# Expert layers of a two-layer decoder step: scatter products summed in PSUM, tokens gathered from unnormed rows, and part of one weight chunk loaded earlier

**Profiler page.** The page is one execution under the profiler, slowest core; times in us unless marked ns, Lnnn a source line. Parts: engine busy times, 40 slices in busy tenths (PEclk is TensorE's granted clock), DMA queues, the critical chain, the costliest instruction groups (busy, mean ns, idle before and its releaser), DMA issues.

```text
span 1584.9 us, 24014 instructions
## 1 busy us (share of the span) xinstructions
PE 1509.3 (95%) x9279; PEld 852.7 (54%) x9279; DVE 617.2 (39%) x1433; ACT 444.1 (28%) x1246; POOL 132.4 (8%) x286
## 2 busy tenths in 40 slices
PE   9999989999999898899999999999999999898897
PEld 6877777533333333334977877766543333333332
DVE  4589993322222122123633444554421323122123
ACT  3488872211111111112243142231311211111112
POOL 1222231100000000001001202230000000000000
PEclk9999999999999999999999999999999999999999
DMA  9668778799999999999634957697999999999996
GB/s 343 223 213 274 244 226 363 240 423 427 426 423 428 427 425 427 428 424 400 233 140 148 344 176 248 179 272 291 355 425 425 425 426 425 428 426 426 428 424 264
DMA packets 112621, 542.37 MB, mean 342 GB/s; under 512 B 9452, under 2 KB 34228, under 8 KB 80242
## 3 DMA queue, kind: packets, MB, share of 16 engines
q1 hardware_dynamic: 95414, 485.20, 76.1%
q0 software_dynamic: 16800, 55.53, 11.6%
q10 hardware_dynamic: 316, 0.37, 0.1%
HBM read 524.81 MB, written 16.45 MB: 342 GB/s over the span
## 4 chain that ended last, share of the span: by engine, by line
PE 60%; DMA 22%; DVE 10%; ACT 5%; issue 2%; POOL 1%; SPq 0%; DVEq 0%; ACTq 0%; POOLq 0%
PE bank L1152 19%; DMA ring<-in_moe_w_gate_up 11%; PE bank L1174 10%; DMA arena<-in_moe_w_gate_up 8%; PE bank L1557 6%; PE bank L1486 3%; PE bank L1459 3%; PE bank L965 3%; PE bank L1577 3%; PE bank L1137 2%; DMA arena<-sample_queries 2%; PE bank L1852 2%; PE bank L1163 2%; DVE arena L2754 1%; ACT arena L2230 1%
## 5 line engine op out<-in xcount | busy, mean ns | idle before, releaser
L1152 PE MATMUL bank<-ring,arena 128*64 128x512 f32 x1536 | 342.9, 599 | 26.8 <-DMA ring<-in_moe_w_gate_up 26.8
L1152 PEld LDWEIGHTS bank<-ring,arena 128*64 128x64 f32 x1536 | 113.7, 138 | 251.4 <-issue 246.2
L1557 PE MATMUL bank<-hT,ring 128*128 128x264 f32 x928 | 221.3, 390 | 0.2
L2589 DVE TENSOR_TENSOR arena<-arena,bank 128x512 f32<-128x512 f32 x32 | 34.3, 1073 | 419.8 <-ACT arena L1980 419.8
L1557 PEld LDWEIGHTS bank<-hT,ring 128*128 128x128 f32 x928 | 170.9, 190 | 32.1 <-issue 3.2
L1174 PE MATMUL bank<-ring,arena 128*32 128x512 f32 x1536 | 170.9, 594 | 1.9 <-DMA ring<-in_moe_w_down 0.6
L1980 ACT ACTIVATE arena<-bank 128x512 f32<-128x512 f32 x32 | 19.1, 597 | 431.4 <-PE bank L1152 431.4
L1152 PE MATMUL bank<-arena 128*64 128x512 f32 x512 | 116.8, 608 | 12.5 <-DMA arena<-in_moe_w_gate_up 12.5
L2530 DVE SCALAR_TENSOR_TENSOR arena<-arena 128x1024 f32<-128x1024 f32 x30 | 38.5, 1284 | 179.5 <-ACT arena L1991 179.5
L1174 PEld LDWEIGHTS bank<-ring,arena 128*32 128x32 f32 x1536 | 49.2, 110 | 105.8 <-issue 99.5
L2520 DVE TENSOR_TENSOR X<-X,bank 128x512 f32<-128x512 f32 x128 | 80.5, 681 | 42.4 <-PE bank L1163 42.4
(11 more groups left out here) (389 smaller groups left out, 1736.0 us busy)
## 6 DMA issues: line engine op xcount, KB each, us to landing
ring<-in_moe_w_gate_up SPq DMA_DIRECT2D x56, 2048.0 KB, 25.1
ring<-in_moe_w_gate_up SPq DMA_DIRECT2D x76, 1024.0 KB, 17.6
ring<-in_moe_w_down SPq DMA_DIRECT2D x32, 2048.0 KB, 24.3
arena<-in_moe_w_gate_up SPq DMA_DIRECT2D x28, 2048.0 KB, 23.0
ring<-in_attn_qkv SPq DMA_DIRECT2D x18, 2048.0 KB, 11.9
ring<-in_moe_w_down SPq DMA_DIRECT2D x32, 1024.0 KB, 23.9
arena<-in_moe_w_down SPq DMA_DIRECT2D x12, 2048.0 KB, 26.9
ring<-in_ssm_in_proj SPq DMA_DIRECT2D x10, 2048.0 KB, 14.7
```

What stands on the lines that cost most here:

```text
L1152: mm = pe.matmul(bank[j][e * SLOTS:(e + 1) * SLOTS, :], Xg[:, 4 * half + k, 2 * (p % 2) + e, :], weights(2 * half + e, p, kept_used)[:, k, ...
L1557: mm = pe.matmul(bank[i % 2][:, 0:T], wv[:, k, (i % 4) * P:(i % 4 + 1) * P], hT[:, k, :], start=(n == 0), stop=(n == DT - 1))
```

**Timings so far.**

| what | before |
|---|---|
| time, median of three | 1591.06 us |
| profiled execution: time, span | 1586.9 us, 1584.9 us |
| TensorE busy | 1509.3 us (95%) |
| VectorE busy | 617.2 us (39%) |
| ScalarE busy | 444.1 us (28%) |
| DMA moved | 542.37 MB, mean 342 GB/s |
| granted TensorE clock, mean | 0.993 |
| L1152, gate and up, from `ring` / from `arena` | 342.9 us x1536 / 116.8 us x512 |
| L2520, scatter results added to `X` | 80.5 us x128, 681 ns each |

**Computes.**

```python
def hier_moe(t, w_route_group, w_route_expert, w_gate_up, w_down):
    # t is the normed input, (264, 1024)
    grp = jnp.argmax(g_logits, axis=-1)                      # one of 4 groups
    top_v, top_i = lax.top_k(e_prob, TOP_K_INNER)            # 2 of its 8 experts
    ...
    for g in range(N_EXPERT_GROUPS):
        gu = jnp.einsum('td,edf->tef', t, w_gate_up[g])      # 1024 -> 512 gate, 512 up
        act = silu(gu[..., :512]) * gu[..., 512:] * combine[:, g, :, None]
        out = out + jnp.einsum('tef,efd->td', act, w_down[g])
    return out                                               # added to the residual
```

**Change tried.** The products of the scatter accumulate in four banks of PSUM (4, 5, 6, 7) over all pairs of a layer, and VectorE adds the four banks to `X` once, at the end. The gather reads `X` itself, and the norm's factor goes into a second matrix `Pr = Pm * rstd`; `xn_e` is gone, and ScalarE copies the second half of the residual rows to `X` before it norms the sample rows. The gather's results move to banks 2 and 3, which the transposes of `Cm` and the down products also use, so TensorE waits there for VectorE. The samples' sum is multiplied (L1242) before the second half of the last pair's gate and up. The room left by `xn_e` holds 12 KB of each 16 KB row of chunk 21 (1.5 MB), loaded ahead once per layer; `kept[0]` is asked for earlier and `kept[1]` later. The residual sum goes to `xT` and no longer to `hT`. GpSimd's area for DMA descriptors is 4 KB.

```diff
+PART = 3072
...
-                    if half is not None:
+                    if q is None and c == KEPT - 2:
+                        if half:
+                            sp.sem_inc(done, 16)
+                            return
+                        part = slice(0, CH - PART)
+                    elif half is not None:
...
                         sp.dma_start(late[1], before[:, CH // 2:CH]).then_inc(s_aux, 16)
-                sp.wait_ge(s_oc, DT * (l + 1))
-                sp.dma_start(kept[1], fixed[:, CH // 2:CH]).then_inc(s_xld, 16)
+                        sp.dma_start(kept[0], fixed[:, 0:CH // 2]).then_inc(s_aux, 16)
+                        if l == 0:
+                            sp.wait_ge(s_g, XT_TILES)
+                        else:
+                            sp.wait_ge(kvst, kv_stores(NGRP))
+                        sp.dma_start(part_21, gu[bass.ds(7, 1), 1].rearrange("o p n -> (o p) n")[:, CH - PART:CH]).then_inc(s_aux, 16)
                 sp.wait_ge(s_ot, 8 * l + 6)
                 sp.wait_ge(m_ex, 3 * l + 1)
-                sp.dma_start(kept[0], fixed[:, 0:CH // 2]).then_inc(s_aux, 16)
+                sp.dma_start(kept[1], fixed[:, CH // 2:CH]).then_inc(s_xld, 16)
...
+                def channels(t, d):
+                    q, k = d // 4, d % 4
+                    return X[:, t, 512 * q:512 * q + 512].rearrange("r (p k) -> r k p", k=4)[:, k, :]
...
-                    out = bank[4 + i % 2][:, 0:16 * FREE].rearrange("p (d e t s) -> p d e t s", d=2, e=4, t=TILES)
+                    out = bank[2 + i % 2][:, 0:16 * FREE].rearrange("p (d e t s) -> p d e t s", d=2, e=4, t=TILES)
...
-                            mm = pe.matmul(out[:, c, :, t, :], xn_e[:, t, d * P:(d + 1) * P], Pm[:, t, :, :],
+                            mm = pe.matmul(out[:, c, :, t, :], channels(t, d), Pr[:, t, :, :],
                                            start=True, stop=True)
...
-                def scatter(t, q, b):
+                def scatter(t, q, first=False, last=False):
...
-                    pe.matmul(bank[b][:, :], CmT[r, :], ysl[r, q, :], start=True, stop=True).then_inc(s.sc, 1)
+                    mm = pe.matmul(bank[SUM_BANK[t][q]][:, :], CmT[r, :], ysl[r, q, :], start=first, stop=last)
+                    if last:
+                        mm.then_inc(s.sc, 1)
...
+                        if h == 1 and last:
+                            pe.wait_ge(s.ys, it * 4 + p + 2)
+                            for q in range(2):
+                                samples_so_far(q)
...
                         if h == 1 and not last:
                             scatter_second_half()
+                        if h == 1 and not last:
+                            pe.wait_ge(s.xg, it * 8 + 4 * f + 5)
+                            gather(2)
+                            pe.wait_ge(s.xg, it * 8 + 4 * f + 6)
+                        elif at_end:
+                            pe.wait_ge(s.ys, it * 4 + p + 4)
                         pe.wait_ge(s.cm, it * 4 + p + 1)
                         transpose(bank[3][:, 0:P], Cm[:, h, :, :, :].rearrange("p t e s -> p (t e s)")).then_inc(s.tp, 1)
 
                         if h == 1 and not last:
-                            for i in range(2, 4):
-                                pe.wait_ge(s.xg, it * 8 + 4 * f + 3 + i)
-                                gather(i)
-                        if at_end:
-                            samples_so_far(1)
+                            pe.wait_ge(s.cpt, it * 4 + p + 2)
+                            gather(3)
+                            pe.wait_ge(s.xg, it * 8 + 4 * f + 7)
...
+                residual_rows(l, 1)
                 act.wait_ge(m_ge, 3 * l + 1)
-                act.wait_ge(s_ot, 8 * l + 6)
-                for t in (2, 0, 1):
-                    r = ROWS[t]
-                    for q in range(2):
-                        rows = xn_e[0:r, t, :] if t < 2 else xn_s[0:r, :]
...
+                for q in range(2):
+                    ins = act.activation(xn_s[0:NS, 512 * q:512 * q + 512].rearrange("r (k p) -> r k p", k=4),
...
-                residual_rows(l, 1)
...
                     ins.then_inc(s.peq, 1)
+                    v.wait_ge(s.peq, n * 2 + 1)
+                    v.tensor_tensor(Pr[:, :, :, :], Pm[:, :, :, :],
+                                    rstd[:, 0:TILES].unsqueeze(2).unsqueeze(3).to_broadcast([P, TILES, 4, FREE]),
+                                    ALU.mult).then_inc(s.peq, 1)
...
-    nc = bacc.Bacc("TRN2", target_bir_lowering=False, num_devices=1, dynamic_dma_scratch_size=8192)
+    nc = bacc.Bacc("TRN2", target_bir_lowering=False, num_devices=1, dynamic_dma_scratch_size=4096)
```

More of the change, by code:

```diff
@@ L129, in bass_hybrid_step @@
         more_i = sb("more_i", [1, 2], I32)
-        ARENA = 22330
+        ARENA = 23354
         arena = sb("arena", [P, ARENA])
@@ L228, in bass_hybrid_step @@
         m = Area()
[L229 to L231 removed]
+        gfin = ring[:, (MOE_SLOT[1] + 3) % RING, 0:D]
         Xg = m(DT, 4, SLOTS)
         Pm = m(TILES, 4, FREE)
+        Pr = m(TILES, 4, FREE)
         xn_s = Area(m.at)(2 * DE)
         sg = m(DE)
[L236 to L237 removed]
         actT = m(4, P)
@@ L241, in bass_hybrid_step @@
         CmT = m(P)
+        lg = Area(m.at)(3, EG + NE)
         ysl = m(2, 512)
+        sel8 = m(2, SLOTS)
+        Cm = m(2, TILES, 2, HALF)
         g_a, g_b, g_oh = m(3, EG), m(3, EG), m(3, EG)
@@ L250, in bass_hybrid_step @@
         cnt_s = m(8)
+        assert m.at <= CT * T
+        m = Area(CT * T)
         acc_s = m(2, 512)
-        sel8 = m(2, SLOTS)
         selT = m(NS)
@@ L255, in bass_hybrid_step @@
         wcol = m(ROUNDS * PAIRS + 1)
-        Cm = m(2, TILES, 2, HALF)
+        part_21 = m(PART)
         extra = [m(CH) for i in range(DEEP - RING)]
@@ L261, in bass_hybrid_step @@
         assert m.at <= ARENA - CT * (3 + NS) and m.at <= ARENA - DT * (EG + NE)
-        lgTs = [Area(at)(3 * P) for at in (5856, 3104)]
-        wr = [Area(at)(DT, EG + NE) for at in (7392, ARENA - DT * (EG + NE))]
-        spare = [Area(XT_TILES * T), Area(xn_e_end)]
+        lgTs = [Area(at)(3 * P) for at in (5784, 3104)]
+        wr = [Area(at)(DT, EG + NE) for at in (5760, ARENA - DT * (EG + NE))]
+        spare = [Area(XT_TILES * T), Area(2 * D)]
         sq = [m(2, T) for m in spare]
@@ L466, in bass_hybrid_step @@
         VAR_BASE = (0, 2, 3, 5, 6)
-        XN_BASE = (0, 2, 5, 7, 10)
+        XN_BASE = (0, 2, 3, 5, 6)
         TP_BASE = (0, DT, DT + 1, 2 * DT + 1)
@@ L1017, in second_norm @@
                 pe.wait_ge(s_xa, 8)
-                for d in (2, 3, 7):
+                for d in (0, 1, 7):
                     turned(d, (0,))
                 pe.wait_ge(s_xa, 10)
-                for d in (2, 3, 7):
+                for d in (0, 1, 7):
                     turned(d, (1,))
-                for d in range(2):
+                for d in (4, 5):
                     turned(d, (0, 1))
                 pe.wait_ge(s_xa, 12)
-                for d in range(4):
+                for d in (0, 1, 4, 5):
                     turned(d, (2,)).then_inc(n_tp, 1)
-                for d in (4, 5):
+                for d in (2, 3):
                     turned(d, range(3)).then_inc(n_tp, 1)
@@ L1099, in pair_landed @@
                     chunk_landed(j + 1, it, p, kept_used)
+                    if not kept_used and 6 * p + j + 1 == KEPT - 2:
+                        pe.wait_ge(s_aux, 64 + 48 * (l + 1))
                 def loaded_ahead(j, p, kept_used):
@@ L1124, in weights, with up_rows @@
                     return w.rearrange("p (k n) -> p k n", k=4)
+                def up_rows(half, e, p, k, j, kept_used):
+                    at = k * 2 * DE + j * DE - (CH - PART)
+                    if not kept_used and (half, e, p) == (1, 1, 3) and at >= 0:
+                        return part_21[:, at:at + DE]
+                    return weights(2 * half + e, p, kept_used)[:, k, j * DE:(j + 1) * DE]
+                def channels(t, d):
+                    q, k = d // 4, d % 4
+                    return X[:, t, 512 * q:512 * q + 512].rearrange("r (p k) -> r k p", k=4)[:, k, :]
                 def down_rows(e, p, k, kept_used):
@@ L1152, in gate_and_up @@
                                 mm = pe.matmul(bank[j][e * SLOTS:(e + 1) * SLOTS, :], Xg[:, 4 * half + k, 2 * (p % 2) + e, :],
-                                               weights(2 * half + e, p, kept_used)[:, k, j * DE:(j + 1) * DE],
+                                               up_rows(half, e, p, k, j, kept_used),
                                                start=(half == 0 and k == 0), stop=(half == 1 and k == 3))
@@ L1170, in down @@
                             pe.wait_ge(s.cpt, it * 4 + p + 2)
+                            if gathered:
+                                pe.wait_ge(s.xg, it * 8 + 4 * (p // 2) + 8)
                         for e in range(2):
@@ L1188, in gather_pair @@
                         for t in range(TILES):
```

(104 more changed lines are left out.)

47 lines of the change are left out of this document (17 added, 30 removed).

**Estimate beforehand.** The prediction took the stream of weights to bound both layers of experts. Its terms, 2 x (3.7 + 1.0 - 1.4) = 6.6 us less, gave 1584.5 us, between 1577 and 1593.

**Outcome.** Run time went up by 3.2%.

The change makes the kernel slower: 1642.97 us (median of four, 1638.13 to 1649.71) against 1592.82 us for the kernel before in the same comparison, a ratio of 1.0319 with a 95% interval of 1.0274 to 1.0364. The forecast was 1584.5 us.

What follows compares the result with a forecast made beforehand.

Steps and rivals of the forecast that it cites:

- most of what the change does: Both layers' experts: VectorE's dropped additions into X (80.5 us on the page) delayed nobody, so are off the path.
- a slack of about a tenth: TensorE deep in layer 0's experts, busy 71.48 of 80 us: its new waits for VectorE should hide there.
- The bytes ahead: Weight stream: 1.5 MB of chunk 21 taken out at 425 GB/s saves 3.7 us per layer.
- The room for the bytes: Router stage of layer 1: DMA share 0.82, some 3.6 us of 20 idle, so the bytes loaded ahead fit.
- The samples' products moved out of the tail: End of a layer: two sample products of 0.96 us and their second half leave the tail, about 1 us saved per layer.
- The longer router: Router: residual copies precede ScalarE's sample norms; ranks, product Pr and gathers come later, costing 1.4 us per layer.
- The way to the other side: After the gathers in banks 2 and 3: waits don't hide, 17 us, buffers free later, about 1601 us; slower overall 0.12.
- the smaller descriptor area: Attention: it could hold up GpSimd's transfers where TensorE has work of its own; no size given.
- VectorE's saved additions: Additions into X that fall away, 80.5 us on the page, delayed nobody, so they lie off the path.

**Why the prediction was wrong.**

The main cause of the outcome is the step with which the gather reads its stationary operand. Before, ScalarE normed the rows and in the same pass sorted their channels, so that each gather load read 128 neighbouring floats, 192 ns. The change gathers from the unnormed rows themselves and takes every fourth float, 329 ns a load, for 576 loads on the two lines of the gather. With nothing but neighbouring columns put back in the changed kernel, the time was 1590.25 us in place of 1642.97 us (ratio to before 0.9992, 0.9975 to 1.0009). With nothing but the step put into the kernel before, it was 1627.1 us (ratio 1.0227).

The step that failed. The forecast took the gather for unchanged in cost and found "most of what the change does" off the path, since both layers of experts were bound by the stream of weights and TensorE had a slack of about a tenth. Its sum had no term for the gather's loads. The diff showed the new access pattern, and the trace of before had the price of a load, 192 ns; the forecast does not speak of either. In numbers: the gather's products of one double pair of experts (two pairs that share one gather) went from 3.74 to 8.09 us on TensorE, and the cycle from one double pair to the next from 51.5 to 55.9 us or more. Over a layer TensorE's busy time grew by 33.5 and 35.3 us with the step alone and by 42 and 43 us in the changed kernel, more than the 22 us that TensorE had idle (444.2 us less 421.8 busy). So TensorE set the pace nearly to the end of a layer, and the two stages went from 444.2 and 443.3 us to 468.8 and 470.8 us.

The slack was misread too. The tenth was read from 640 to 720 us, where TensorE was busy 71.48 of 80 us; from 400 to 480 us it was busy 79.42 of 80 us before the change already. Over a whole layer the idle 22 us are a twentieth, and there was next to none in the first half.

What the step alone doesn't explain. In the kernel before it costs 18.7 and 19.5 us a layer, in the changed kernel 24.7 and 27.4 us. A part of either goes with the granted clock. In both kernels with the slow loads its mean was 0.90 and 0.89 from the start of layer 0's experts to 350 us, where it was 1.00 before the change and with neighbouring columns put back: the first 32 slow products ran without a gap, and the clock fell behind them. Later in the layer the traces show two differences: a cycle is half a microsecond longer in the changed kernel where nothing else happens, and there the clock falls again in four of six cycles of layer 0, which draws 7.00 us of down products out to 8.0 to 8.5 us; together those four cycles lose 6.4 us. Before the fall in each of these cycles the last 16 slow products of a double pair ran in two pieces, with a wait of 0.37 us for ScalarE between them; in one of the four the clock had also fallen behind the first 16, which run in one piece (0.50 from 589 to 592 us, with TensorE busy throughout). With the step alone, where all 32 run in two unbroken groups of 16, the clock was 1.00 from 350 us to the end of that stage; with the wait and quick loads it was 1.00 in the first 200 us of the stage. So slow loads stand before all of these falls and the wait before most of them, but the two cycles without a fall have both as well. What the wait adds is not shown, as no run varied it by itself.

The bytes ahead. The forecast took 3.7 us per layer off the stream for 1.5 MB of a chunk loaded ahead. Loading them ahead cost nothing visible (attention took 392.5 us with them and 392.4 us without), but the gain was given back: with quick loads the experts took 444.0 and 444.3 us with those bytes ahead and 444.1 and 443.8 us without. About 100 us into the experts the DMA engines idled 3.4 us of 20 with the bytes ahead (share 0.83) and 0.4 us without (0.98), because the next buffers came free at the same moment, 21.26 us after the last issue, in both. The term was right as bytes and wrong as time: the first half of a layer runs at the pace at which TensorE gives buffers back, and a lead in the stream is worth nothing there. The kernel without the bytes ahead was 4.5 us slower by the medians; in the profiled executions that difference lies ahead of layer 0's experts, and its cause stays open. The room for the bytes was misplaced as well: of the 3.6 us that the DMA engines idled from 1120 to 1140 us, little lay in the router stage, as the 20 us before the first gather product had a share of 0.97 and the 20 us behind it 0.84.

The small terms. The samples' products moved out of the tail were put at 1.0 us a layer; in layer 1, from the landing of the last chunk to the last addition, the time was 17.33 us before and 16.94 us with quick loads, 0.4 us less. The longer router was put at 1.4 us; from the router's sums of squares to the first gather product it was 5.71 us before and 6.55 us with quick loads, 0.8 us more. Together that is 0.4 us more, as the two terms gave; but each was put about 0.6 us too high, so the agreement is luck.

The way to the other side that was named, TensorE's waits for VectorE behind the gathers in the shared banks, some 17 us and 1601 us, is not what happened: with quick loads those waits are all there and the time is that of before. From 295 to 640 us TensorE then waited 2.2 us before gather products, in six waits, for ScalarE's copy out of bank 3, and 0.3 us for VectorE. The guess that the smaller descriptor area might hold up attention did not come true: attention took 392.5 us with it and 392.8 us before. That VectorE's saved additions are worth nothing held: it is busy 36 us less per layer and no stage is shorter.

**What to carry to other kernels.**

A copy that also sorts data is paid for by whoever reads it next: before a diff drops such a copy, price the access pattern that the reader then has, on the engine that reads, by its loads in the trace. A slack of a tenth on TensorE holds only for the stretch from which it was read, and it is soon spent when one of its lines doubles. And bytes taken out of a full stream shorten a stage only if buffers come free early enough to use the lead; look at what releases the next transfers before dividing bytes by bandwidth.

**What the runs showed of the hardware that was not expected.**

A 128x128 float32 stationary load takes 192 ns from neighbouring columns, 196 ns from every second and 329 ns from every fourth, and the product behind it goes from 275 to 281 and 397 ns; so a step of 8 bytes is nearly free and one of 16 bytes makes a load 1.7 times as long.

TensorE's granted clock can fall to its lower level while its products follow each other without a gap. In the kernel before with the step alone, TensorE ran 32 gather products with slow loads in 7.69 us and was busy without a break, and from 304 to 308 us the clock was 0.50 (1.2 GHz); with quick loads, the kernel before had 1.00 at the same place. In the changed kernel TensorE was busy 7.63 of 8 us in the stretch with the last of a double pair's slow loads, and its clock was 0.90.
